# Engines no longer wait for their own last operation outside attention and gates

### What is the reference?

```python
z = rmsnorm(h) @ w_in        # q|k|v|gate_a|q_idx|k_idx|w_idx|q_h|f_h|i_h|gate_h|merge_a|merge_b
# A: indexer scores, top-k causal keys (256), softmax attention over them, times silu(gate_a)
# B: gated recurrence, f = lb + (1-lb) sigmoid(f_h)
S_t = diag(f_t) S_{t-1} + (1-f_t) i_t^T ;  o_t = S_t^T silu(q_h)
ya = (att * silu(gate_a)) @ w_a
yb = (rmsnorm(o) * silu(gate_h)) @ w_b
mixed = sigmoid(merge_a) * ya + sigmoid(merge_b) * yb
h = h + rmsnorm(mixed @ w_out)
h = h + sigmoid(h @ w_pg) * (p @ w_pp)
```

### Which lines change?

Calls of `run` get `wait=False` where the next operation on the same engine does not read what this one writes, or where a later semaphore wait covers it. In the merge the two signalling memsets go: the loads of gate buffers wait on the semaphores of the operations that read them, and `merged` is signalled by the adding step alone. Top-k, attention and the later gate projections keep their waits. A few waits are added where a value is needed later (`hg_state` in the scan, `merged` in the merge, `hg_out_kept` and `hg_last_kept` ahead of the squares).

```diff
+        def gate_used(u):
+            if u <= HP:
+                return sem("att_gated"), u
+            kind, x = [e for e, g in gate_no.items() if g == u - 1][0]
+            return (sem("gated"), x + 1) if kind == "norm" else freed(seg["merge"][0] + x)
...
-                        sp.wait_ge(*((sem("att_gated"), u) if u <= HP else (sem("gate_used"), u - HP)))
+                        sp.wait_ge(*gate_used(u))
...
                         run(nc.gpsimd.tensor_tensor(lo[:, ks], raw[:, ks], hi[:, ks].bitcast(fp32), ALU.subtract),
-                            s_ if k + step < kc else sem("w_split"))
+                            s_ if k + step < kc else sem("w_split"), wait=False)
...
-                    run(nc.gpsimd.tensor_tensor(kl, kl, decay(g, l, True), ALU.mult), sem("hg_keys"))
+                    run(nc.gpsimd.tensor_tensor(kl, kl, decay(g, l, True), ALU.mult), sem("hg_keys"), wait=False)
...
-                run(A(hn_hi[:, :, t], o[:, :, 0:r], ACT.Copy), sem("hn_high"))
+                run(A(hn_hi[:, :, t], o[:, :, 0:r], ACT.Copy), sem("hn_high"), wait=False)
...
-                    run(A(rel[x % NREL][:, 0:w], o[:, 0:w], ACT.Relu, scale=HD ** -0.5), sem("ring_free"))
+                    run(A(rel[x % NREL][:, 0:w], o[:, 0:w], ACT.Relu, scale=HD ** -0.5), sem("ring_free"), wait=False)
...
                     q = side(hq, g, l - 1, True)
-                    run(V.tensor_tensor(q, q, decay(g, l - 1, False), ALU.mult), sem("hg_q"))
+                    run(V.tensor_tensor(q, q, decay(g, l - 1, False), ALU.mult), sem("hg_q"), wait=False)
...
-                run(V.copy_predicated(*cols), sem("hg_pairs_kept"))
+                run(V.copy_predicated(*cols), sem("hg_pairs_kept"), wait=False)
...
                 if i >= 1:
                     dve.wait_ge(sem("hg_out"), i)
+                    dve.wait_ge(sem("hg_state"), i)
...
-                                               op1=ALU.add), ch if h < HH - 1 else sem("hg_state"))
+                                               op1=ALU.add), ch if h < HH - 1 else sem("hg_state"), wait=False)
...
-                run(V.tensor_tensor(oT[:, h, :], oT[:, h, :], gl[g % NGL], ALU.mult), sem("gated"))
-                run(V.memset(stat[0:1, 1:2], 0.0), sem("gate_used"))
+                run(V.tensor_tensor(oT[:, h, :], oT[:, h, :], gl[g % NGL], ALU.mult), sem("gated"), wait=False)
...
+                if m > KD:
+                    dve.wait_ge(sem("merged"), m - KD)
...
-                for j, (p_, d_) in enumerate(t_parts(n, mixT[:, blk, :] if kind == "ya" else mt)):
-                    run(V.tensor_tensor(d_, p_, g_parts[j][1], ALU.mult), free_sem["dve", n % 2] if j else ch)
+                (p0, d0), (p1, d1) = t_parts(n, mixT[:, blk, :] if kind == "ya" else mt)
+                run(V.tensor_tensor(d0, p0, g_parts[0][1], ALU.mult), ch, wait=False)
+                run(V.tensor_tensor(d1, p1, g_parts[1][1], ALU.mult), free_sem["dve", n % 2], wait=kind == "yb")
                 if kind == "yb":
-                    run(V.tensor_tensor(mixT[:, blk, :], mixT[:, blk, :], mt, ALU.add), ch)
-                run(V.memset(stat[0:1, 1:2], 0.0), sem("gate_used"))
-                run(V.memset(stat[0:1, 1:2], 0.0), sem("merged"))
+                    run(V.tensor_tensor(mixT[:, blk, :], mixT[:, blk, :], mt, ALU.add), sem("merged"), wait=False)
```

More of the change, by code:

```diff
@@ L922, in _ @@
                 units_to(slots[seg["merge"][0] + m][2] + 3)
-            sp.wait_ge(sem("merged"), NMS + 1)
+            sp.wait_ge(sem("merged"), KD + 1)
             def p_load(i):
@@ L1122, in _ @@
             split_to(UO + 1)
-            pool.wait_ge(sem("merged"), NMS + 1)
+            pool.wait_ge(sem("merged"), KD + 1)
             split_to(UO + 4)
@@ L1701, in job_high @@
                     t = slice(t0, t0 + tn)
-                    run(A(kwT[0:KIW, t], o[0:KIW, 0:tn], ACT.Copy), ch)
-                    run(A(kiT[0:64, t], o[0:64, 0:tn], ACT.Copy), ch)
-                    run(A(kiT[64:128, t], o[0:64, 0:tn], ACT.Copy), sem("ki_kept"))
+                    run(A(kwT[0:KIW, t], o[0:KIW, 0:tn], ACT.Copy), ch, wait=False)
+                    run(A(kiT[0:64, t], o[0:64, 0:tn], ACT.Copy), ch, wait=False)
+                    run(A(kiT[64:128, t], o[0:64, 0:tn], ACT.Copy), sem("ki_kept"), wait=False)
                     return
                 if j == 2:
-                    run(A(qiS[:, slots[n][4], :], o[:, SEQ - t0:NT - t0], ACT.Copy), ch)
+                    run(A(qiS[:, slots[n][4], :], o[:, SEQ - t0:NT - t0], ACT.Copy), ch, wait=False)
                 for e, (hi, _lo, p_) in enumerate(qi_pieces(q)):
-                    run(A(hi, p_, ACT.Copy), sem("qi_high") if e else ch)
+                    run(A(hi, p_, ACT.Copy), sem("qi_high") if e else ch, wait=False)
             run(A(rs[:, 0:1], epst, ACT.Sqrt), ch)
@@ L1737, in keep @@
                     (p0, d0), (p1, d1) = t_parts(n, dst[:, blk, :])
-                    run(A(d0, p0, ACT.Copy, scale=scale), ch)
-                    run(A(d1, p1, ACT.Copy, scale=scale), f)
+                    run(A(d0, p0, ACT.Copy, scale=scale), ch, wait=False)
+                    run(A(d1, p1, ACT.Copy, scale=scale), f, wait=False)
                     return
@@ L1744, in keep @@
                 if half == 0:
-                    run(A(dst[:, 0:6, blk:blk + w], v[:, 0:6, 0:w], ACT.Copy), f)
+                    run(A(dst[:, 0:6, blk:blk + w], v[:, 0:6, 0:w], ACT.Copy), f, wait=False)
                 else:
-                    run(A(dst[:, 6:QT, blk:blk + w], v[:, 0:QT - 6, 0:w], ACT.Copy), ch)
-                    run(A(dst[0:NS, QT, blk:blk + w], v[0:NS, QT - 6, 0:w], ACT.Copy), f)
+                    run(A(dst[:, 6:QT, blk:blk + w], v[:, 0:QT - 6, 0:w], ACT.Copy), ch, wait=False)
+                    run(A(dst[0:NS, QT, blk:blk + w], v[0:NS, QT - 6, 0:w], ACT.Copy), f, wait=False)
             rn = 0
@@ L1893, in _ @@
                 act.wait_ge(sem("hg_out"), i + 1)
-                run(A(oT[:, :, P * i:P * i + P], four(bank(3 + i % 2)), ACT.Copy), sem("hg_out_kept"))
+                run(A(oT[:, :, P * i:P * i + P], four(bank(3 + i % 2)), ACT.Copy), sem("hg_out_kept"), wait=False)
                 if 2 <= i < 2 + HP:
                     act.wait_ge(sem("att_gated"), i - 1)
-                    run(A(att_hi[:, i - 2, :], attT[:, i - 2, :], ACT.Copy), sem("att_high"))
+                    run(A(att_hi[:, i - 2, :], attT[:, i - 2, :], ACT.Copy), sem("att_high"), wait=False)
             act.wait_ge(sem("hg_sout"), 1)
-            run(A(oT[:, :, SEQ:NT], four(bank(0))[:, :, 0:NS], ACT.Copy), sem("hg_last_kept"))
+            run(A(oT[:, :, SEQ:NT], four(bank(0))[:, :, 0:NS], ACT.Copy), sem("hg_last_kept"), wait=False)
+            act.wait_ge(sem("hg_out_kept"), QT)
+            act.wait_ge(sem("hg_last_kept"), 1)
             act.wait_ge(sem("hg_state"), QT)
@@ L1920, in _ @@
                 act.wait_ge(sem("gated"), h + 1)
-                run(A(o_hi[:, h, :], oT[:, h, :], ACT.Copy), sem("o_high"))
+                run(A(o_hi[:, h, :], oT[:, h, :], ACT.Copy), sem("o_high"), wait=False)
             def mix_high(blk, t0, t1, s_):
-                run(A(mix_hi[blk // 4][:, blk % 4, t0:t1], mixT[:, blk, t0:t1], ACT.Copy), s_)
+                run(A(mix_hi[blk // 4][:, blk % 4, t0:t1], mixT[:, blk, t0:t1], ACT.Copy), s_, wait=False)
             def mix_high_sample(blk, s_):
-                run(A(mix_both[blk][:, 0:NS], mixT[:, blk, SEQ:NT], ACT.Copy), s_)
+                run(A(mix_both[blk][:, 0:NS], mixT[:, blk, SEQ:NT], ACT.Copy), s_, wait=False)
             for blk in range(KD - 1):
-                act.wait_ge(sem("merged"), KD + blk + 1)
+                act.wait_ge(sem("merged"), blk + 1)
                 mix_high_sample(blk, ch)
                 mix_high(blk, 0, SEQ, sem("mix_high"))
-            act.wait_ge(sem("merged"), NMS)
+            act.wait_ge(sem("merged"), KD)
             mix_high(KD - 1, MT, SEQ, sem("mix_high"))
             mix_high_sample(KD - 1, sem("mix_high"))
-            act.wait_ge(sem("merged"), NMS + 1)
+            act.wait_ge(sem("merged"), KD + 1)
             mix_high(KD - 1, 0, MT, sem("mix_high"))
@@ L1945, in h_high @@
                     if i < QT:
-                        run(A(tile(mix_hi[j], i), o[:, 4 * j:4 * j + 4, :], ACT.Copy), sem("h_high"))
+                        run(A(tile(mix_hi[j], i), o[:, 4 * j:4 * j + 4, :], ACT.Copy), sem("h_high"), wait=False)
                     else:
                         k = 6 * j
-                        run(A(mix_both_[j][:, :, 0:NS], o[:, k:min(k + 6, KD), 0:NS], ACT.Copy), sem("h_high"))
+                        run(A(mix_both_[j][:, :, 0:NS], o[:, k:min(k + 6, KD), 0:NS], ACT.Copy), sem("h_high"),
+                            wait=False)
             for b in range(2):
@@ L1959, in _ @@
                     act.wait_ge(sem("u_summed"), c // 2 + 1)
-                run(A(o, u_, ACT.Square, scale=D ** -0.5, accum_out=gss[0:r, 4 * i + c:4 * i + c + 1]), sem("u_kept"))
```

(4 more changed lines are left out.)

76 lines of the change are left out of this document (39 added, 37 removed).

### What does the profiler show before the change?

How to read it: one execution, slowest core, us unless ns; L and a number is a source line. 1 busy time by engine, 2 the same in 40 slices (tenths; PEclk the granted TensorE clock), 3 DMA queues, 4 the chain that set the end, 5 groups by cost and what they waited for, 6 DMA issues and landing times.

```text
span 1500.1 us, 28877 instructions
## 1 busy us (share of the span) xinstructions
PE 1444.8 (96%) x10644; PEld 1306.9 (87%) x10644; DVE 925.6 (62%) x1670; ACT 494.0 (33%) x916; POOL 524.9 (35%) x548
## 2 busy tenths in 40 slices
PE   8999999999999999999999999988989999998999
PEld 8988999999999999999867666667888998887897
DVE  5348632799999999700176666657984566138222
ACT  5336533122233111112256666662016312333010
POOL 6422252345533223626022222221553354225030
PEclk9999999999999999999999999999989999999999
DMA  7021242132333323121287788864025543223111
GB/s 233 1 85 46 64 132 80 45 102 73 102 118 131 102 73 130 57 71 60 73 299 251 262 289 280 288 215 165 2 86 168 177 149 104 83 79 102 46 36 43
DMA packets 116942, 183.67 MB, mean 122 GB/s; under 512 B 24961, under 2 KB 75202, under 8 KB 116802
## 3 DMA queue, kind: packets, MB, share of 16 engines
q1 hardware_dynamic: 100930, 146.16, 29.2%
q0 software_dynamic: 11264, 34.61, 6.9%
q10 hardware_dynamic: 4608, 1.05, 0.3%
HBM read 147.95 MB, written 33.83 MB: 121 GB/s over the span
## 4 chain that ended last, share of the span: by engine, by line
PE 84%; DVE 7%; ACT 3%; issue 3%; POOL 2%; DMA 0%; ACTq 0%; SPq 0%; DVEq 0%; POOLq 0%
PE PS L1161 32%; PE PS L1238 7%; PE PS L1589 4%; PE PS L1588 4%; PE PS L1587 4%; PE PS L1202 4%; PE PS L1168 3%; PE PS L1381 2%; PE PS L1343 2%; PE PS L1395 2%; PE PS L1373 2%; PE PS L1417 2%; PE PS L1364 2%; PE PS L1443 2%; ACT buf L1873 1%
## 5 line engine op out<-in xcount | busy, mean ns | idle before, releaser
L1161 PE MATMUL PS<-hn_hi,w_two 128*128 128x384 f32 (+1 forms) x1632 | 396.1, 326 | 0.0
L1161 PEld LDWEIGHTS PS<-hn_hi,w_two 128*128 128x128 f32 x1632 | 287.7, 188 | 0.0
L1161 PE MATMUL PS<-hn_lo,w_two 128*128 128x384 f32 (+1 forms) x816 | 266.2, 326 | 0.0
L2104 DVE TENSOR_SCALAR_CACHE_REDUCE buf<-buf,buf 128x384 f32<-128x384 f32 (+6 forms) x224 | 243.4, 1152 | 1.1
L983 POOL TENSOR_TENSOR w_two<-buf,w_two 128x512 fp32r<-128x512 f32 (+1 forms) x153 | 222.3, 1453 | 12.1
L977 POOL CAST w_two<-buf 128x2048 fp32r<-128x2048 f32 (+2 forms) x43 | 75.9, 1766 | 412.0 <-DMA buf<-in_w_in_dram 141.6
L744 POOL DMA_DIRECT2D buf<-in_cache_v_dram x128 | 72.7, 568 | 234.9 <-PE PS L1417 127.4
L1161 PEld LDWEIGHTS PS<-hn_lo,w_two 128*128 128x128 f32 x816 | 153.2, 188 | 0.0
L2161 DVE CUSTOM_DVE_ANT_0 buf<-PS,buf 128x1024 f32<-128x1024 f32 (+7 forms) x64 | 48.5, 758 | 144.6 <-PE PS L1343 109.4
L1873 ACT ACTIVATE buf<-PS 128x512 f32<-128x512 f32 (+4 forms) x200 | 101.6, 508 | 100.1 <-PE PS L1373 65.8
L1587 PE MATMUL PS<-w_two,mix_hi 128*128 128x256 f32 (+1 forms) x352 | 119.9, 341 | 7.1 <-POOL w_two L983 5.2
(11 more groups left out here) (308 smaller groups left out, 2810.1 us busy)
## 6 DMA issues: line engine op xcount, KB each, us to landing
buf<-in_cache_k_dram SPq DMA_DIRECT2D x128, 256.0 KB, 4.7
buf<-in_cache_v_dram POOLq DMA_DIRECT2D x128, 256.0 KB, 4.9
buf<-in_w_in_dram SPq DMA_DIRECT2D x26, 1024.0 KB, 6.0
gates_scratch<-buf SPq DMA_DIRECT2D x40, 544.0 KB, 3.0
buf<-gates_scratch SPq DMA_DIRECT2D x40, 544.0 KB, 4.8
buf<-in_x_prompt_dram SPq DMA_DIRECT2D x16, 512.0 KB, 4.6
out_dram<-buf SPq DMA_DIRECT2D x20, 256.0 KB, 2.2
out_dram<-buf SPq DMA_DIRECT2D x2, 2048.0 KB, 8.0
```

The source lines that it names most:

```text
L1161: last = mm(ps[0:min(w, P), 512 * j:512 * j + tn], wt[:, k, P * half:min(w, P * half + P)], xt_[:, k, t0:t0 + tn], start=m == 0, stop=m == ...
L2104: run(V.tensor_scalar(marks[j][0:r], v, t, None, op, ALU.add, accum_out=CN[0:r, j:j + 1]), ch, wait=j == NJ - 1)
```

### How long did it take before?

| | before |
|---|---|
| median time of 3 runs | 1502.68 us (1501.87 to 1506.94) |
| span of the profiled execution | 1500.1 us |
| TensorE busy | 1444.8 us (96%) |
| VectorE busy | 925.6 us (62%), 1670 operations |
| ScalarE busy | 494.0 us (33%), 916 operations |
| GpSimd busy | 524.9 us (35%), 548 operations |
| chain that ended last | TensorE 84%, VectorE 7%, ScalarE 3%, issue 3%, GpSimd 2% |

### What did the forecast say?

The prediction took TensorE to bound the kernel, busy 1444.8 of 1500.1 us. Its terms, 5 + 1.5 + 1.5 + 0.7 + 0.5 = 9.2 us, went with a forecast of 1493.5 us, range 1485 to 1501.

### Did it help?

The kernel now needs 1.2% less time.

The changed kernel takes 1483.62 us (median, 1481.99 to 1486.34) against 1502.28 us before: ratio 0.9876, 95% interval 0.9854 to 0.9898, 18.7 us less. Timed once more beside later experiments it took 1483.24 us against 1501.24 us, ratio 0.9889 (0.9871 to 0.9906).

The account below looks back on a forecast made before the run.

Parts of the forecast that it names:

- The level stage, predicted 5 us: Level stage of the gated recurrence, 1028 to 1095 us, led by VectorE: some 65 ns hidden per operation over 99 operations.
- the 130 ns that do not depend on width: Level stage: fixed part of a VectorE operation, from a line through 293 ns (128 wide) and 775 ns (512 wide).
- The cut from 6.4 to 5 us: Level stage: 6.4 us hidden, counted as 5 because TensorE's 58.68 us becomes the limit and dependences between levels remain.
- All else, predicted 4.2 us: Everything outside the level stage: end of the merge 1.5, after 1260 us 1.5, start 0.7, recurrence norm 0.5 us.
- end of the merge 1.5: 1242 to 1260 us: VectorE busy 16.28 of 18 us in 23 chained operations, two memsets per merge step gone; 1.5 us.
- last stage 1.5: After 1260 us: TensorE stands still 11 us, the largest entry for the weight split, which keeps its order; 1.5 us.
- start 0.7: Normalisation at the kernel's start: it leaves 3 us, of which 0.7 us may go.
- norm 0.5: Norm of the recurrence: gives 0.5 us.
- The rival that VectorE and GpSimd slow each other: Level stage: elementwise products slow each other, 28 GpSimd operations grow 0.3 us each; about 1508 us; chance of slower 0.05.

### Why was the prediction wrong: the level stage was near by luck, the rest sized at less than half?

The main cause of the 17 to 19 us is that engines no longer wait for their own last operation in the stages where TensorE waits for them: 7.1 us in the levels of the recurrence (VectorE and GpSimd), 3.1 us in the norm (ScalarE, mostly two table loads that moved off the path), 1.2 us in the indexer (ScalarE). Fewer stretches of TensorE at half speed come on top, at most 4.6 us. With the level stage alone freed the kernel before took 1493.71 us beside 1500.81, a gain of 7.1 us; with all but the level stage freed its ratio to the kernel before was 0.9928, a gain of 10.8 us (7.5 to 14.1).

**The level stage, predicted 5 us.** The mechanism was right, and the size near by luck. The estimate was that 65 ns are hidden per operation, half of the 130 ns that do not depend on width; the stage lost 6.46 us over 106 VectorE operations, 61 ns each, or 4.7 us and 45 ns each with VectorE alone freed (64.78 us); the rest is GpSimd's. But 61 ns is what is left of two larger terms, as VectorE and GpSimd show in the stage. Before, then after (start, us):

```profile
1045.88 1.51 POOL L1100 TENSOR_TENSOR buf<-buf,buf 128x512 f32<-128x512 f32 x1 [0.76 <-PE PS L1443]
1046.06 1.53 DVE L2219 COPY_PREDICATED buf<-buf,PS 128x256 f32<-128x256 uint8 x2
1047.63 0.69 DVE L2200 TENSOR_TENSOR buf<-buf,buf 128x512 f32<-128x512 f32 x1
1048.35 1.53 DVE L2219 COPY_PREDICATED buf<-buf,PS 128x256 f32<-128x256 uint8 x2
```

```profile
1037.19 1.51 POOL L1107 TENSOR_TENSOR buf<-buf,buf 128x512 f32<-128x512 f32 x1 [0.70 <-PE PS L1450]
1036.95 1.33 DVE L2230 COPY_PREDICATED buf<-buf,PS 128x256 f32<-128x256 uint8 x2
1038.09 1.16 DVE L2211 TENSOR_TENSOR buf<-buf,buf 128x512 f32<-128x512 f32 x1
1039.17 1.33 DVE L2230 COPY_PREDICATED buf<-buf,PS 128x256 f32<-128x256 uint8 x2
```

Before, VectorE left 34 ns on average between one operation and the next; after, the next starts 88 ns on average before the last has ended. That is 122 ns per operation, nearly all of the 130, and 12.7 us over the stage. Against it, the 28 products of 128x512 went from 768 to 1059 ns on average, 8.2 us in all. One that starts while GpSimd's product has over 0.15 us left ends 0.55 us after GpSimd's (above, 1039.25 after 1038.70), and any other takes 0.69 us; in the kernel before this gives the length of all 28 within 3 ns, in the changed one of 26 within 8 ns. Without the waits VectorE reaches its product earlier and meets GpSimd's more often.

The cut from 6.4 to 5 us, made because TensorE's busy time of 58.68 us would become the limit, was a small error: 67.00 less 6.4 is 60.6 us, still above 58.68, and the stage, 69.52 us when cut at its first and last matmuls, came to 63.06. The busy time was no fixed floor either: between the same matmuls it fell from 58.62 to 56.52 us.

Overlap shows in the scan too, where four independent multiply-adds stand in one row of VectorE's timeline (start, us). First the kernel before, then the changed one:

```profile
1106.72 1.50 DVE L2244 SCALAR_TENSOR_TENSOR buf<-buf,buf,PS 128x128 f32<-128x128 f32 x4
1108.25 1.50 DVE L2253 SCALAR_TENSOR_TENSOR buf<-buf,buf,PS 128x128 f32<-128x128 f32 x4
```

```profile
1094.00 1.11 DVE L2256 SCALAR_TENSOR_TENSOR buf<-buf,buf,PS 128x128 f32<-128x128 f32 x4
1095.03 1.11 DVE L2265 SCALAR_TENSOR_TENSOR buf<-buf,buf,PS 128x128 f32<-128x128 f32 x4
```

The overlap did not shorten the scan itself, as told below. The second group follows the first after 1.03 us instead of 1.53, and 0.08 us before the first has ended. The Trainium skill, VectorE: DVE Perf Modes, section Two Vector instructions with no wait between them, describes when an instruction is held until all earlier ones have finished; by that rule one that is not held starts earlier. This trace agrees, by these 0.08 us.

**All else, predicted 4.2 us (end of the merge 1.5, last stage 1.5, start 0.7, norm 0.5), measured 10.8 us (7.5 to 14.1).** This is the step that failed. The sum looked for stages that VectorE leads, gave 0.5 us to the norm and nothing to the indexer, where ScalarE's waits count, and put the clock at nothing, all without a reason. ScalarE freed alone gained 3.5 us (ratio 0.9978, 0.9962 to 0.9994), and putting its waits back cost 7 us. Two places show how.

- The norm was given 0.5 us. At a clock of 1.00 on both sides it went from 21.79 to 18.74 us with ScalarE alone freed, 3.1 us; with ScalarE's waits put back it took 21.82 us again. The changed kernel's own profile shows half of it, 20.28 us, since its clock was 0.92 there; in its second profile the stage took 18.63 us. ScalarE's timeline shows what happened. Before, then after:

```profile
1146.76 2.25 ACT L1915 ACTIVATE buf<-buf 128x1088 f32<-128x1088 f32 x2
1150.16 1.28 ACT L1909 ACT_TABLE_LOAD   x1 [1.15 <-PE PS L1550]
1151.46 0.90 ACT L1909 ACTIVATE buf<-PS,buf 128x768 f32<-128x768 f32 x1
...
1167.40 1.28 ACT L1909 ACT_TABLE_LOAD   x1 [4.56 <-PE PS L1550]
1168.69 0.90 ACT L1909 ACTIVATE buf<-PS,buf 128x768 f32<-128x768 f32 x1
```

```profile
1132.38 2.11 ACT L1924 ACTIVATE buf<-buf 128x1088 f32<-128x1088 f32 x2
1134.50 1.28 ACT L1918 ACT_TABLE_LOAD   x1
1136.33 0.90 ACT L1918 ACTIVATE buf<-PS,buf 128x768 f32<-128x768 f32 x1 [0.55 <-PE PS L1557]
...
1147.16 1.28 ACT L1918 ACT_TABLE_LOAD   x1
1152.94 0.90 ACT L1918 ACTIVATE buf<-PS,buf 128x768 f32<-128x768 f32 x1 [4.49 <-PE PS L1557]
```

  Before, the load of the logarithm's table started only when TensorE's sums were there, and 1.28 us of it lay on the path. Without the wait for the squares it runs at once, while TensorE works on the sums. The stage has two such places. With ScalarE alone freed the time from the start of TensorE's sums to its next product fell from 5.01 to 3.58 us at the first and from 4.87 to 3.53 at the second, 2.8 of the 3.1 us together, of which the two loads can be 2.6.
- The first half of the indexer was given nothing and became 1.2 us shorter; with ScalarE's waits back it took 91.65 us, as before (91.80), and with ScalarE alone freed 90.88. TensorE writes there into three banks in turn, which ScalarE empties, and its waits for ScalarE in that line fell from 2.6 to 1.8 us.

**The clock, not in the sum.** TensorE runs at 2.4 GHz, and after a stall for some time at 1.2. The granted clock averaged 0.991 over the runs of the kernel before and 0.994 over those of the changed one; (1 - 0.991) x 1501 and (1 - 0.994) x 1483 are 13.5 and 8.9 us. How much of the difference of 4.6 us is time is not shown. With TensorE kept busy in nine stalls and every wait left in, the clock rose to 0.997 on average and the kernel took 1500.32 us, no less; but the added matmuls delay the kernel too (the scan by 0.9 to 1.2 us). On the other side, the three runs of the kernel before that had a granted clock of 0.994 took 1495.98 to 1498.67 us, on average 4 us less than the mean of its 78 runs with a recorded clock, and still 13.6 us more than the four runs of the changed kernel at that clock; the clock may there be a sign of other delays as well. Where TensorE was the limit it did count: filling two stalls alone, one of 2.5 us ahead of the fourth turn of the input and one of 1.5 us ahead of the turn of the keys, shortened those stages by 1.6 and 0.8 us, and the kernel by about 2 (ratio 0.9985, 0.9973 to 0.9997). These are nearly all of what the same stages gained in the changed kernel, 2.0 and 0.8 us, so there the gain is clock and not waits. It is no sure gain: in a kernel that kept every wait there, without a fill, the two stages took 61.38 and 52.73 us in the profiled execution, as short as with the fills. The scan, which the sum left out, is a third such stage: 46.76 us at a clock of 0.96 before, 44.98 at 1.00 after, and 44.99 at 1.00 with all of VectorE's waits in place. The Trainium skill, TensorE: Matmul & The Clock Gate, section HAM oscillation, describes such a return to the low clock after waits; the trace agrees, with a granted clock of 0.97 in the stage behind the first stall and 1.00 once it was filled.

**What adds up.** Levels 7.1, norm 3.1, indexer 1.2 and merge 0.8 make 12.2 us, close to the 13.6 us between runs of equal clock; with at most 4.6 for the clock they make 16.8 of the 17 to 19 us. VectorE alone gained 7.0 and ScalarE alone 3.5 us, which leaves 6.5 to 8.5. GpSimd's waits are 1.7 us of that, in the levels (part of the 7.1), which took 64.78 us with them put back and 63.06 without; clock may be the rest, as the granted clock averaged 0.993 with VectorE alone and 0.991 with ScalarE alone freed, under the 0.994 of the whole change. That is argued and not shown. The first stage, where the first tiles are turned, was 1.5 us shorter between the two profiled executions; that is scatter, since it took 18.84 us in a kernel that kept all its waits there, and 18.79 in the changed one.

**The memsets and the merge, part of 1.5 us.** Wrong: with only the memsets left out the kernel took 1501.5 us beside 1500.93. The end of the merge became 0.7 us shorter and the merge as a whole 0.8.

**The last stage, 1.5 us.** It was 3.3 us shorter between the two profiled executions. With only ScalarE and VectorE freed there the ratio was 0.9993 (0.9978 to 1.0009), from 3.3 us less to 1.4 us more, so the term is neither borne out nor refuted.

**The rival that VectorE and GpSimd slow each other.** This was the prediction's way to a slower kernel. The slowing came, but on the other engine. GpSimd's 28 products were to grow by 0.3 us each and went from 1258 to 1298 ns; VectorE's 28 grew by 0.29 us each, 8.2 us in all, as told with the level stage. The stage was 6.5 us shorter all the same, because 12.7 us were hidden.

### What carries over to other kernels?

A wait of VectorE for its own last operation cost some 122 ns here, 34 of gap and 88 of overlap that could not happen; a stage keeps less of that where the engine runs into another one sooner, 61 ns per operation in the levels. Such waits counted wherever an engine hands short operations to TensorE, also on ScalarE, busy for a third of the span: follow the chain through all engines of a stall and add up their waits, with the table loads that stand behind them. Inside attention, left out of the change, the same edit gave 9 us more. Filling stalls with matmuls that nobody reads paid only in two stages that TensorE limits.

### What was not expected of the hardware?

- A table load of ScalarE (1.28 us) starts ahead of the data that its activation waits for, once no wait for an earlier result stands in front of it: it began right after the squares, 1.83 us ahead of its activation, where before it came 1.15 us after them and ended with the activation waiting.
- A VectorE product of 128x512 with both inputs in SBUF that starts while GpSimd's product runs is held by it: it ended 0.55 us after GpSimd's, up to 1.47 us after its own start, instead of taking 0.69 us.
- A higher granted clock alone bought no time in the levels: 0.95 to 1.00 with the stage at 69.52 and 69.41 us.
- A stage can gain from waits taken away elsewhere: the scan kept VectorE's waits and still took 44.99 us instead of 46.76, as its clock was 1.00 and not 0.96; in two other executions it took 50.17 and 50.08 us, at 0.89 and 0.90.
- One kernel's runs differ, and its clock with them: the kernel before ran between 1495.85 and 1507.69 us in a single comparison, at a granted clock of 0.993 in the shortest and 0.987 in the longest.
